# Latent attention in one layer of a three-block kernel: the product of values and probabilities as three short products over pairs of query tiles

## The chip, the cores and the metric

The kernel runs on one core of a Trainium2 chip. The metric is the device time of one execution in microseconds (us). All names of engines are those of the profile: PE multiplies, DVE is VectorE, ACT is ScalarE, POOL is GpSimd, SP is SyncE, which here issues DMAs.

## What is computed

The reference runs three blocks over 1024 latent tokens (and 256 context tokens in the first two). The change lies in the second one, multi-head latent attention, and there in what follows the queries, keys and values:

```python
def attend(qs):
    qn, qr = qs
    s = jnp.einsum('bqhd,bkhd->bhqk', qn, k_nope) + jnp.einsum('bqhr,bkr->bhqk', qr, k_rope)
    p = jax.nn.softmax(s.astype(jnp.float32), axis=-1).astype(v.dtype)
    return jnp.einsum('bhqk,bkhd->bqhd', p, v)
```

There are 8 heads, 1024 queries (8 tiles of 128) and 1280 keys (10 tiles of 128). A head has 128 plain and 64 rotated columns of queries and keys, and 128 columns of values. The result is multiplied by a gate z and goes into the output projection of the next stage.

## The kernel before, in words

Most products of the kernel are made from operands split in two: a high part (the float32 value rounded to the short type fp32r) and a low part (what the rounding left). `product` (line 56) multiplies high by high, high by low and low by high into one accumulator, three short matmuls with a weight load each (lines 60 to 62). The attention stage `phase_latent_attention` (from line 3072) does so for the scores, but multiplies probabilities by values in full float32, where the profile has two records for each matmul.

The stage works through 64 steps, one for each head and query tile, with s = 8 h + qt. Each engine has its own program, and semaphores order them. In step s:

- PE makes the scores of tile s into the tile `ps` (3 chunks of 512, 512 and 256 keys, five short matmuls each; the last two, lines 3155 and 3156, add the rotated columns), then turns the probabilities of tile s-1 with 10 transposes (line 3166) into `tr`, then multiplies the turned probabilities of tile s-2 by the values (10 float32 matmuls, line 3176) into `po`. `ps` and `tr` exist once: the scores of the next tile wait for the exponential of this one (`exps`), and the next transposes wait until ACT has copied `tr` (`turned_sb`).
- DVE takes the maximum over the first two chunks (line 3234) and the third (line 3236), negates it (line 3238), waits for the exponential, takes the reciprocal of the sum (line 3240), scales the probabilities (line 3242, `probs`), multiplies the output of tile s-2 by the gate (line 3249), and, at qt = 1, 3 and 5, makes the low part of the next head's k, q or rotated q (`split_lo`, line 3223).
- ACT makes the exponential with its sum (line 3202), copies the turned tile s-1 out of `tr` (line 3209), and, at qt = 1, 3 and 5, makes the high part of the next head's k, q or rotated q (`split_hi`, line 3185). At qt = 6 it makes the high part of the previous head's output (`high_part`, line 3189).
- SP loads k, q and rotated q of the next head as soon as the low parts of this one are made. POOL loads values and gate, and makes the low part of a finished head's output (`low_part`, line 3106).

The order on every engine is the order of its program, written out by hand. The end of a step in the DVE program (lines 3240 to 3251) reads:

```python
                        nc.vector.reciprocal(rc[:, b:b + 1], sm[:, b:b + 1]).then_inc(recs, 1)
                        ...
                        nc.vector.tensor_scalar(e[:, b], e[:, b], rc[:, b:b + 1], None, ALU.mult).then_inc(probs, 1)
                    ...
                        nc.vector.tensor_tensor(o, po[:, u % 2, 0:P], o, ALU.mult).then_inc(outs, 1)
                    if h + 1 < NH and qt in when:
                        split_lo(h + 1, when[qt])
```

The stage after it begins with the output projection `phase_odd_out`, which needs all of `mix`; a barrier of all engines lies between.

Of the kernel before, what the change touches and what calls it, by code (L numbers as in the profile page):

```python
# [3071 lines left out]
def phase_latent_attention(g, mix, ring):  # L3072
# [3 lines left out]
    NU = NH * NQ  # L3076
    CHUNK = [(0, BANK), (BANK, BANK), (2 * BANK, T - 2 * BANK)]
    k_loaded, q_loaded, r_loaded, kr_loaded = (g.sem(f"ma_{x}_loaded") for x in ("k", "q", "qr", "kr"))
    z_loaded = [g.sem(f"ma_z_loaded{j}") for j in range(2)]
    mix_hi, mix_lo = g.sem("ma_mix_hi"), g.sem("ma_mix_lo")  # L3080
    v_loaded = [g.sem(f"ma_v_loaded{j}") for j in range(2)]
    kr_hi, kr_lo = g.sem("ma_kr_hi"), g.sem("ma_kr_lo")
# [3 lines left out]
    turned, turned_sb, pv, outs = (g.sem(f"ma_{x}") for x in ("turned", "turned_sb", "pv", "out"))  # L3086
    both = (slice(0, 64), slice(64, 128))
    with ExitStack() as ctx:
        def sb(x, shape, dt=F32):
            return ctx.enter_context(nc.sbuf_tensor(f"ma_{x}", shape, dt))  # L3090
        k, q, qr, v = sb("k", [P, T]), sb("q", [P, LAT]), sb("qr", [P, LAT]), sb("v", [P, 2, NT, P])
        k_hi, k_lo = sb("k_hi", [P, 2, T], F32R), sb("k_lo", [P, 2, T], F32R)
        q_hi, q_lo = sb("q_hi", [P, 2, LAT], F32R), sb("q_lo", [P, 2, LAT], F32R)
        qr_hi, qr_lo = sb("qr_hi", [P, 2, LAT], F32R), sb("qr_lo", [P, 2, LAT], F32R)
        kr = sb("kr", [P, T], F32R)
        e, pt, out = sb("e", [P, 2, T]), sb("pt", [P, 2, T]), sb("out", [P, 2, LAT])
# [4 lines left out]
        splits = [(k, k_hi, k_lo, k_loaded, 16), (q, q_hi, q_lo, q_loaded, 16), (qr, qr_hi, qr_lo, r_loaded, 32)]  # L3101
        when = {1: 0, 3: 1, 5: 2}

        def low_part(pool, h):
            pool.wait_ge(mix_hi, h + 1)
            nc.gpsimd.tensor_tensor(mix[1][:, h], out[:, h % 2], mix[0][:, h].bitcast(F32), ALU.subtract).then_inc(mix_lo, 1)

        with nc.Block() as block:
            @block.sync
            def _(sp):  # L3110
                sp.dma_start(e[:, 0], g.krT[0]).then_inc(kr_loaded, 16)
                for h in range(NH):
                    if h:
                        sp.wait_ge(lo_done, 3 * h - 2)
                    sp.dma_start(k[:], g.knT[h]).then_inc(k_loaded, 16)
                    if h:
                        sp.wait_ge(lo_done, 3 * h - 1)
                    sp.dma_start(q[:], g.qnT[h]).then_inc(q_loaded, 16)
                    if h:
                        sp.wait_ge(lo_done, 3 * h)  # L3120
                    for r in both:
                        sp.dma_start(qr[r], g.qrT[h // 2, both[h % 2]]).then_inc(r_loaded, 16)
# [19 lines left out]
            def _(pe):  # L3142
                pe.wait_ge(kr_lo, 1)
                for s in range(NU + 2):
                    if s < NU:
                        h, qt = divmod(s, NQ)
                        j, qs = h % 2, slice(qt * P, qt * P + P)
                        if qt == 0:
                            pe.wait_ge(lo_done, 3 * h + 3)
                        if s:  # L3150
                            pe.wait_ge(exps, s)
                        for c, (o, n) in enumerate(CHUNK):
                            ks, d = slice(o, o + n), ps[:, o:o + n]
                            product(nc, d, (q_hi[:, j, qs], q_lo[:, j, qs]), (k_hi[:, j, ks], k_lo[:, j, ks]), True, False)
                            nc.tensor.matmul(d, qr_hi[:, j, qs], kr[:, ks], start=False, stop=False)
                            mm = nc.tensor.matmul(d, qr_lo[:, j, qs], kr[:, ks], start=False, stop=True)  # L3156
                            if c == 1:
                                mm.then_inc(most, 1)
                        mm.then_inc(scored, 1)
                    if 1 <= s <= NU:  # L3160
                        u = s - 1
                        pe.wait_ge(probs, u + 1)
                        if u:
                            pe.wait_ge(turned_sb, u)
                        for t in range(NT):
                            mm = nc.tensor.transpose(tr[:, t * P:t * P + P], e[:, u % 2, t * P:t * P + P], g.ident[:])
                        mm.then_inc(turned, 1)
                    if s >= 2:
                        u = s - 2
                        h = u // NQ  # L3170
                        pe.wait_ge(v_loaded[h % 2], 16 * (h // 2 + 1))
                        pe.wait_ge(turned_sb, u + 1)
                        if u >= 2:
                            pe.wait_ge(outs, u - 1)
                        for t in range(NT):
                            mm = nc.tensor.matmul(po[:, u % 2, 0:P], v[:, h % 2, t], pt[:, u % 2, t * P:t * P + P],  # L3176
                                                  start=t == 0, stop=t == NT - 1)
                        mm.then_inc(pv, 1)

            @block.scalar  # L3180
            def _(act):
                def split_hi(h, x):
                    raw, hi, lo, loaded, n = splits[x]
                    act.wait_ge(loaded, n * (h + 1))
                    nc.scalar.activation(hi[:, h % 2], raw[:], ACT.Copy).then_inc(hi_done, 1)

                def high_part(h):
                    act.wait_ge(outs, NQ * (h + 1))
                    nc.scalar.activation(mix[0][:, h], out[:, h % 2], ACT.Copy).then_inc(mix_hi, 1)

                act.wait_ge(kr_loaded, 16)
                nc.scalar.activation(kr[:], e[:, 0], ACT.Copy).then_inc(kr_hi, 1)
# [3 lines left out]
                for s in range(NU + 1):  # L3196
                    h, qt = divmod(s, NQ)
                    if s < NU:
                        act.wait_ge(negated, s + 1)
                        if s >= 2:  # L3200
                            act.wait_ge(turned, s - 1)
                        nc.scalar.activation(e[:, s % 2], ps[:, 0:T], ACT.Exp, bias=nm[:, s % 2:s % 2 + 1],  # L3202
                                             accum_out=sm[:, s % 2:s % 2 + 1]).then_inc(exps, 1)
                    if s >= 1:
                        u = s - 1
                        act.wait_ge(turned, u + 1)
                        if u >= 2:
# [11 lines left out]
            def _(dve):  # L3219
                def split_lo(h, x):  # L3220
                    raw, hi, lo, loaded, n = splits[x]
                    dve.wait_ge(hi_done, 3 * h + x + 1)
                    nc.vector.tensor_tensor(lo[:, h % 2], raw[:], hi[:, h % 2].bitcast(F32), ALU.subtract).then_inc(lo_done, 1)

                dve.wait_ge(kr_hi, 1)
                nc.vector.tensor_tensor(kr[64:128], e[64:128, 0], kr[64:128].bitcast(F32), ALU.subtract).then_inc(kr_lo, 1)
                for x in range(3):
                    split_lo(0, x)
                for s in range(NU + 2):
                    h, qt = divmod(s, NQ)  # L3230
                    b = s % 2
                    if s < NU:
# [5 lines left out]
                        nc.vector.tensor_scalar(nm[:, b:b + 1], mx[:, b, 0:1], mx[:, b, 1:2], -1.0, ALU.max, ALU.mult).then_inc(negated, 1)  # L3238
# [3 lines left out]
                        nc.vector.tensor_scalar(e[:, b], e[:, b], rc[:, b:b + 1], None, ALU.mult).then_inc(probs, 1)  # L3242
                    if s >= 2:
                        u = s - 2
                        o = out[:, u // NQ % 2, (u % NQ) * P:(u % NQ) * P + P]
                        dve.wait_ge(pv, u + 1)
                        if u % NQ == 0:
                            dve.wait_ge(z_loaded[u // NQ % 2], 16 * (u // NQ // 2 + 1))
# [557 lines left out]
def build(nc, ins, out, debug=None, upto=99):  # L3806
# [9 lines left out]
    with ExitStack() as ctx:  # L3816
# [71 lines left out]
        with ExitStack() as operands:  # L3888
            with ExitStack() as tiles:
                ring = open_ring(g, tiles, "second_ring", [g.ins["od_w_o"][m] for m in range(KD)] + rnn + qk2  # L3890
                                 + [out2[x, a] for x in (1, 0) for a in range(KD // 2)])
                with ExitStack() as streams:
                    with ExitStack() as x:
                        og = [x.enter_context(nc.sbuf_tensor(f"og_{part}", [P, KD, LAT], F32R, side="right")) for part in ("hi", "lo")]
                        phase_latent_attention(g, og, ring)
# [146 lines left out]
```

## Time and profile before

| what | value |
|---|---|
| median of 3 runs | 3335.54 us (3333.82 to 3340.45) |
| profiled execution, from its first to its last instruction (span) | 3326.8 us |
| median run less that span | 8.7 us |
| attention stage, first score matmul to last DVE multiplication | 1558.1 to 1970.6 us of the span |
| PE busy over the whole span | 3060.5 us (92%) |
| DVE busy | 2028.1 us (61%) |
| ACT busy | 1425.3 us (43%) |
| POOL busy | 458.5 us (14%) |

The page gives the profiled execution by its span alone; what lies around it is taken from the median run, 8.7 us longer. Times in the rows below are counted in us from the start of the span. An instruction's row gives its start, its duration, engine, line, what it writes and reads, and in brackets the idle time of its engine just before it with what ended that. A matmul's duration reaches over the start of the next one; the step from start to start is what a stream of them costs.

### The profile page before, as it was taken

The numbers are of one execution on the slowest core, as the hardware profiler recorded it, in microseconds if no ns is written. First come the engines' busy times: TensorE is split into PE (matmuls) and PEld (weight loads), VectorE is DVE, ScalarE is ACT, GpSimd is POOL, SyncE is SP. The second block draws the span as 40 slices with busy tenths as digits, with TensorE's granted clock in tenths as the row PEclk, the third lists the DMA queues.
The fourth block names the chain that finished last, engine by engine and source line by source line (L and its number), as shares of the span: only waits on it lengthen the run. The fifth ranks groups of instructions, "written<-read, shape, count | busy, mean of one in ns | idle before, by whom it ended". The sixth has DMA issues, their size and how long they took to land. (4 is left out here: it accounts for less than half of the span.)

```text
span 3326.8 us, 59664 instructions
## 1 busy us (share of the span) xinstructions
PE 3060.5 (92%) x25098; PEld 2545.2 (77%) x25098; DVE 2028.1 (61%) x2955; ACT 1425.3 (43%) x2147; POOL 458.5 (14%) x349
## 2 busy tenths in 40 slices
PE   7999999688887999797999999999798799999999
PEld 5878878577776779565999987777666588888887
DVE  6746446466675623353555534666454788888887
ACT  4434433233332333364444432443465545545443
POOL 0122121121111222200000012312111000000000
PEclk9999999789998999998999999999899899999999
DMA  8432232532314211325111114112310222221853
GB/s 304 147 133 73 86 133 97 123 73 67 67 35 156 80 51 70 123 95 179 49 59 56 37 52 149 51 50 97 140 52 26 93 80 81 89 83 70 310 165 127
DMA packets 204841, 333.18 MB, mean 100 GB/s; under 512 B 73760, under 2 KB 137376, under 8 KB 201120
## 3 DMA queue, kind: packets, MB, share of 16 engines
q1 hardware_dynamic: 181248, 244.56, 22.2%
q0 software_dynamic: 22464, 84.42, 7.5%
q8 instruction: 201, 3.29, 0.4%
q14 instruction: 64, 0.52, 0.1%
q10 hardware_dynamic: 864, 0.38, 0.0%
HBM read 238.48 MB, written 90.83 MB: 99 GB/s over the span
## 5 line engine op out<-in xcount | busy, mean ns | idle before, releaser
L60 PE MATMUL ev_ps<-h_hi,even_ring_hi 128*128 128x512 f32 (+1 forms) x792 | 288.0, 364 | 1.3 <-DVE late_area L808 1.3
L60 PE MATMUL ff_ps<-ff_op,ff_w_hi 128*128 128x512 f32 x672 | 263.1, 392 | 21.2 <-DVE ff_w_lo L3635 18.2
L62 PE MATMUL ev_ps<-h_hi,even_ring_lo 128*128 128x512 f32 (+1 forms) x792 | 280.4, 354 | 0.0
L61 PE MATMUL ev_ps<-h_lo,even_ring_hi 128*128 128x512 f32 (+1 forms) x792 | 280.4, 354 | 0.0
L62 PE MATMUL ff_ps<-ff_op,ff_w_lo 128*128 128x512 f32 x672 | 262.4, 390 | 0.0
L61 PE MATMUL ff_ps<-ff_op,ff_w_hi 128*128 128x512 f32 x672 | 262.4, 390 | 0.0
L60 PEld LDWEIGHTS ev_ps<-h_hi,even_ring_hi 128*128 128x128 f32 x792 | 149.6, 189 | 39.9 <-issue 19.6
L3202 ACT ACTIVATE ma_e<-ma_s,ma_nm 128x1280 f32<-128x1280 f32 x64 | 84.9, 1327 | 216.7 <-DVE ma_nm L3238 216.7
L61 PEld LDWEIGHTS ev_ps<-h_lo,even_ring_hi 128*128 128x128 f32 x792 | 149.7, 189 | 21.7 <-issue 1.7
L62 PEld LDWEIGHTS ev_ps<-h_hi,even_ring_lo 128*128 128x128 f32 x792 | 149.6, 189 | 21.2
L60 PEld LDWEIGHTS ff_ps<-ff_op,ff_w_hi 128*128 128x128 f32 x672 | 126.8, 189 | 48.5 <-DVE ff_w_lo L3635 22.0
L3176 PE MATMUL ma_o<-ma_pt,ma_v 128*128 128x128 f32 x1280 | 153.2, 275 | 0.0
L105 POOL TENSOR_TENSOR even_ring_lo<-even_ring_raw,even_ring_hi 128x1024 fp32r<-128x1024 f32 x33 | 93.7, 2838 | 415.4 <-ACT even_ring_hi L100 415.4
L3176 PEld LDWEIGHTS ma_o<-ma_pt,ma_v 128*128 128x128 f32 x1280 | 147.9, 192 | 0.0
L62 PEld LDWEIGHTS ff_ps<-ff_op,ff_w_lo 128*128 128x128 f32 x672 | 126.7, 189 | 26.7
L61 PEld LDWEIGHTS ff_ps<-ff_op,ff_w_hi 128*128 128x128 f32 x672 | 126.8, 189 | 26.5 <-issue 0.2
L60 PE MATMUL ff_ps<-ff_w_hi 128*128 128x512 f32 x336 | 131.2, 390 | 2.3 <-DVE ff_w_lo L3715 1.8
L62 PE MATMUL ff_ps<-ff_w_hi,ff_w_lo 128*128 128x512 f32 x336 | 130.8, 389 | 0.0
L61 PE MATMUL ff_ps<-ff_w_lo,ff_w_hi 128*128 128x512 f32 x336 | 130.7, 389 | 0.0
L105 POOL TENSOR_TENSOR second_ring_lo<-second_ring_raw,second_ring_hi 128x1024 fp32r<-128x1024 f32 x32 | 80.0, 2499 | 350.5 <-ACT second_ring_hi L100 350.5
L3668 DVE SCALAR_TENSOR_TENSOR h<-h,cols 128x1023 f32<-128x1023 f32 x96 | 122.4, 1276 | 0.5 <-ACT h L3532 0.4
L3234 DVE TENSOR_REDUCE ma_mx<-ma_s 128x1 f32<-128x1024 f32 x64 | 78.2, 1222 | 70.2 <-PE ma_s L3156 70.2
(582 smaller groups left out, 8261.9 us busy)
## 6 DMA issues: line engine op xcount, KB each, us to landing
w_up_raw<-in_w_up SPq DMA_DIRECT2D x48, 512.0 KB, 4.4
w_up_raw<-in_w_down SPq DMA_DIRECT2D x34, 512.0 KB, 5.0
even_ring_raw<-in_ev_w_in POOLq DMA_DIRECT2D x33, 512.0 KB, 3.8
late_area<-in_ada_w SPq DMA_DIRECT2D x32, 512.0 KB, 5.0
ffn_mid<-h POOLq DMA_DIRECT2D x24, 512.0 KB, 2.9
ff_mem<-ffn_mid SPq DMA_DIRECT2D x24, 512.0 KB, 11.1
ar<-late_area SPq DMA_DIRECT2D x8, 1280.0 KB, 5.2
bk<-late_area SPq DMA_DIRECT2D x8, 1280.0 KB, 7.1
```

The source lines that it names most:

```text
L60: nc.tensor.matmul(out, w_hi, x_hi, start=start, stop=False, skip_group_check=resumed)
L61: nc.tensor.matmul(out, w_hi, x_lo, start=False, stop=False, skip_group_check=resumed)
L62: return nc.tensor.matmul(out, w_lo, x_hi, start=False, stop=stop, skip_group_check=resumed)
L105: nc.gpsimd.tensor_tensor(ring.lo[:, a % 2], ring.w[:], ring.hi[:, a % 2].bitcast(F32), ALU.subtract).then_inc(ring.lo_done, 1)
L3176: mm = nc.tensor.matmul(po[:, u % 2, 0:P], v[:, h % 2, t], pt[:, u % 2, t * P:t * P + P], start=t == 0, stop=t == NT - 1)
L3202: nc.scalar.activation(e[:, s % 2], ps[:, 0:T], ACT.Exp, bias=nm[:, s % 2:s % 2 + 1], accum_out=sm[:, s % 2:s % 2 + 1]).then_inc(exps, 1)
L3234: nc.vector.tensor_reduce(mx[:, b, 0:1], ps[:, 0:2 * BANK], AX, ALU.max).then_inc(maxed, 1)
L3668: stt(out=a[:, i:LAT], in0=rows[x_][:, 0:LAT - i], scalar=col(g, "conv_ffn_w", 48 * (2 - i) + at), in1=a[:, i:LAT], op0=ALU.mult, op1=ALU. ...
```

## The change

The values and the turned probabilities are split into high and low parts, and the turned probabilities of two query tiles lie side by side (256 columns), so that `product` serves 256 queries at once: 10 key tiles x 3 short matmuls of 256 columns for each pair of tiles. PE does half of a pair (5 key tiles) in each step. Where the splits come from:

- turned probabilities: ACT's copy out of `tr` becomes the high part (`pt_hi`), and DVE subtracts it from `tr` for the low part (`pt_lo`), as the last thing of each step. PE's next transposes and its products wait for that (`pt_low`).
- values: ACT makes the high part at qt = 7 of the head before (`high_values`), POOL the low part.
- the DVE program is reordered: multiplication by the gate (now 256 columns, every second step) and `split_lo` stand ahead of the wait for the exponential.

Low parts of k, q and values overwrite the raw data, k and q are loaded into two buffers, the rotated query's high and low parts lie in one operand (high in partitions 0 to 63, low in 64 to 127) in a free half of the weight ring, the rotated key is kept as two operands, and the gated output lies where the output's low part will be written.

The diff, cut to its core:

```diff
-            nc.gpsimd.tensor_tensor(mix[1][:, h], out[:, h % 2], mix[0][:, h].bitcast(F32), ALU.subtract).then_inc(mix_lo, 1)
+            nc.gpsimd.tensor_tensor(mix[1][:, h], out[:, h], mix[0][:, h].bitcast(F32), ALU.subtract).then_inc(mix_lo, 1)
...
             def _(sp):
                 sp.dma_start(e[:, 0], g.krT[0]).then_inc(kr_loaded, 16)
                 for h in range(NH):
-                    if h:
-                        sp.wait_ge(lo_done, 3 * h - 2)
-                    sp.dma_start(k[:], g.knT[h]).then_inc(k_loaded, 16)
-                    if h:
-                        sp.wait_ge(lo_done, 3 * h - 1)
-                    sp.dma_start(q[:], g.qnT[h]).then_inc(q_loaded, 16)
+                    if h >= 2:
+                        sp.wait_ge(scored, NQ * (h - 1))
+                    sp.dma_start(k[:, h % 2], g.knT[h]).then_inc(k_loaded[h % 2], 16)
+                    sp.dma_start(q[:, h % 2], g.qnT[h]).then_inc(q_loaded[h % 2], 16)
...
             def _(pool):
                 pool.wait_ge(r_loaded, 32)
                 for h in range(NH):
                     if h >= 2:
-                        pool.wait_ge(pv, NQ * (h - 1))
+                        pool.wait_ge(pv, GH * (h - 1))
                     pool.dma_start(v[:, h % 2], g.vD[:, :, P * h:P * h + P]).then_inc(v_loaded[h % 2], 16)
+                    pool.dma_start(out[:, h], g.zoT[h]).then_inc(z_loaded[h % 2], 16)
+                    pool.wait_ge(v_high, h + 1)
+                    nc.gpsimd.tensor_tensor(v_lo[:, h % 2], v[:, h % 2], v_hi[:, h % 2].bitcast(F32), ALU.subtract).then_inc(v_low, 1)
                     if h >= 2:
                         low_part(pool, h - 2)
-                        pool.wait_ge(mix_lo, h - 1)
-                    pool.dma_start(out[:, h % 2], g.zoT[h]).then_inc(z_loaded[h % 2], 16)
...
+                def turn(u):
+                    pe.wait_ge(probs, u + 1)
+                    if u:
+                        pe.wait_ge(pt_low, u)
+                    for t in range(NT):
+                        mm = nc.tensor.transpose(tr[:, t * P:t * P + P], e[:, u % 2, t * P:t * P + P], g.ident[:])
+                    mm.then_inc(turned, 1)
+
+                def values(i, x):
+                    h = i // GH
+                    if x == 0:
+                        pe.wait_ge(v_low, h + 1)
+                        pe.wait_ge(pt_low, 2 * i + 2)
+                        if i >= 2:
+                            pe.wait_ge(outs, i - 1)
+                    for t in HALVES[x]:
+                        mm = product(nc, po[:, i % 2, 0:PAIR], (v_hi[:, h % 2, t], v_lo[:, h % 2, t]), (pt_hi[:, i % 2, t], pt_lo[:, i % 2, t]),
+                                     t == 0, t == NT - 1)
+                    if x == 1:
+                        mm.then_inc(pv, 1)
...
-                for s in range(NU + 2):
+                for s in range(NU + 3):
                     if s < NU:
...
+                        score(s)
                     if 1 <= s <= NU:
...
+                        turn(s - 1)
+                    if s >= 3:
+                        values((s - 3) // 2, (s - 3) % 2)
...
             def _(act):
...
+                    if s == 0:
+                        high_values(0)
                     if s >= 1:
                         u = s - 1
                         act.wait_ge(turned, u + 1)
-                        if u >= 2:
-                            act.wait_ge(pv, u - 1)
-                        nc.scalar.activation(pt[:, u % 2], tr[:, 0:T], ACT.Copy).then_inc(turned_sb, 1)
+                        if u >= 4 and u % 2 == 0:
+                            act.wait_ge(pv, u // 2 - 1)
+                        A(beside(pt_hi, u), turned_rows, ACT.Copy).then_inc(pt_high, 1)
                     if h + 1 < NH and qt in when:
                         split_hi(h + 1, when[qt])
+                    if h + 1 < NH and qt == 7:
+                        high_values(h + 1)
                     if 1 <= h < NH and qt == 6:
                         high_part(h - 1)
...
             def _(dve):
...
-                        nc.vector.tensor_scalar(nm[:, b:b + 1], mx[:, b, 0:1], mx[:, b, 1:2], -1.0, ALU.max, ALU.mult).then_inc(negated, 1)
+                        ts(nm[:, b:b + 1], mx[:, b, 0:1], mx[:, b, 1:2], -1.0, ALU.max, ALU.mult).then_inc(negated, 1)
+                    if s >= 5 and s % 2 == 1:
+                        evacuate((s - 5) // 2)
+                    if h + 1 < NH and qt in when:
+                        split_lo(h + 1, when[qt])
+                    if s < NU:
                         dve.wait_ge(exps, s + 1)
                         nc.vector.reciprocal(rc[:, b:b + 1], sm[:, b:b + 1]).then_inc(recs, 1)
                         dve.wait_ge(recs, s + 1)
-                        nc.vector.tensor_scalar(e[:, b], e[:, b], rc[:, b:b + 1], None, ALU.mult).then_inc(probs, 1)
-                    if s >= 2:
-                        u = s - 2
-                        o = out[:, u // NQ % 2, (u % NQ) * P:(u % NQ) * P + P]
-                        dve.wait_ge(pv, u + 1)
...
-                        nc.vector.tensor_tensor(o, po[:, u % 2, 0:P], o, ALU.mult).then_inc(outs, 1)
-                    if h + 1 < NH and qt in when:
-                        split_lo(h + 1, when[qt])
-
+                        ts(e[:, b], e[:, b], rc[:, b:b + 1], None, ALU.mult).then_inc(probs, 1)
+                    if 1 <= s <= NU:
+                        u = s - 1
+                        dve.wait_ge(pt_high, u + 1)
+                        tt(beside(pt_lo, u), turned_rows, beside(pt_hi, u).bitcast(F32), ALU.subtract).then_inc(pt_low, 1)
```

`beside(pt, u)` is the half of 128 columns that tile u has in its pair, `HALVES` are key tiles 0 to 4 and 5 to 9, `GH` is 4, the pairs of a head.

## Rows read from the trace of the kernel before

**Rows 1.** Windows: length, busy us of each engine (instructions), granted clock, DMA share, GB/s.

```profile
1600.00:1950.00 350.00, 348.98 (x2509) 323.52 (x2508) 191.18 (x354) 166.86 (x193) 26.87 (x21) 1.00 0.16 49
```

**Rows 2.** Timeline of ACT: the exponentials of steps 1 and 63.

```profile
1572.15 1.33 ACT L3202 ACTIVATE ma_e<-ma_s,ma_nm 128x1280 f32<-128x1280 f32 x1 [6.07 <-DVE ma_nm L3238]
...
1961.78 1.33 ACT L3202 ACTIVATE ma_e<-ma_s,ma_nm 128x1280 f32<-128x1280 f32 x1 [2.74 <-DVE ma_nm L3238]
```

**Rows 3.** Timeline of one step that holds a split of q.

```profile
1630.92 0.50 PE L60 MATMUL ma_s<-ma_k_hi,ma_q_hi 128*128 128x512 f32 x1 [0.17 <-ACT ma_e L3202]
...
1633.32 0.28 PE L60 MATMUL ma_s<-ma_k_hi,ma_q_hi 128*128 128x256 f32 x1
...
1633.52 1.23 DVE L3234 TENSOR_REDUCE ma_mx<-ma_s 128x1 f32<-128x1024 f32 x1 [1.34 <-PE ma_s L3156]
...
1633.92 1.25 PE L3166 MATMUL ma_tr<-ident_sb,ma_e 128*128 128x128 f32 x10
...
1635.01 2.40 PE L3176 MATMUL ma_o<-ma_pt,ma_v 128*128 128x128 f32 x20
...
1635.36 1.33 ACT L3202 ACTIVATE ma_e<-ma_s,ma_nm 128x1280 f32<-128x1280 f32 x1 [3.36 <-DVE ma_nm L3238]
...
1636.68 1.23 ACT L3209 ACTIVATE ma_pt<-ma_tr 128x1280 f32<-128x1280 f32 x1
...
1637.16 0.48 PE L60 MATMUL ma_s<-ma_k_hi,ma_q_hi 128*128 128x512 f32 x1
...
1637.80 1.06 ACT L3185 ACTIVATE ma_q_hi<-ma_q 128x1024 fp32r<-128x1024 f32 x1
...
1638.88 1.23 DVE L3223 TENSOR_TENSOR ma_q_lo<-ma_q,ma_q_hi 128x1024 fp32r<-128x1024 f32 x1 [0.79 <-ACT ma_q_hi L3185]
...
1640.03 1.22 DVE L3234 TENSOR_REDUCE ma_mx<-ma_s 128x1 f32<-128x1024 f32 x1
```

**Rows 4.** Timeline of ACT and DVE in the step ahead of it, with a split of k.

```profile
1622.46 1.33 ACT L3202 ACTIVATE ma_e<-ma_s,ma_nm 128x1280 f32<-128x1280 f32 x1 [3.68 <-DVE ma_nm L3238]
...
1623.78 1.23 ACT L3209 ACTIVATE ma_pt<-ma_tr 128x1280 f32<-128x1280 f32 x1
1623.91 0.16 DVE L3240 RECIPROCAL ma_rec<-ma_sum 128x1 f32<-128x1 f32 x1 [1.49 <-ACT ma_e L3202]
1624.11 0.89 DVE L3242 TENSOR_SCALAR ma_e<-ma_e,ma_rec 128x1280 f32<-128x1280 f32 x1
...
1624.90 1.27 ACT L3185 ACTIVATE ma_k_hi<-ma_k 128x1280 fp32r<-128x1280 f32 x1
1624.91 0.28 DVE L3249 TENSOR_TENSOR ma_out<-ma_o,ma_out 128x128 f32<-128x128 f32 x1
...
1626.20 1.49 DVE L3223 TENSOR_TENSOR ma_k_lo<-ma_k,ma_k_hi 128x1280 fp32r<-128x1280 f32 x1 [1.01 <-ACT ma_k_hi L3185]
...
1627.61 1.22 DVE L3234 TENSOR_REDUCE ma_mx<-ma_s 128x1 f32<-128x1024 f32 x1
...
1628.75 0.41 DVE L3236 TENSOR_REDUCE ma_mx<-ma_s 128x1 f32<-128x256 f32 x1
...
1629.44 1.33 ACT L3202 ACTIVATE ma_e<-ma_s,ma_nm 128x1280 f32<-128x1280 f32 x1 [3.27 <-DVE ma_nm L3238]
```

**Rows 5.** Timeline of POOL: a ring split in the first stage, the attention stage's last instruction.

```profile
74.05 2.39 POOL L105 TENSOR_TENSOR even_ring_lo<-even_ring_raw,even_ring_hi 128x1024 fp32r<-128x1024 f32 x1 [31.80 <-ACT even_ring_hi L100]
...
1971.72 2.34 POOL L3106 TENSOR_TENSOR og_lo<-ma_out,og_hi 128x1024 fp32r<-128x1024 f32 x1 [10.22 <-ACT og_hi L3189]
```

**Rows 6.** One line by itself, DVE's scaling in the first stage: ns min/median/max.

```profile
L674 DVE TENSOR_SCALAR x_rows<-x_rows,mod x24: 405/534/2652, 60.3 to 82.4; 128x512 f32<-128x512 f32 x16, 128x256 f32<-128x256 f32 x8
```

**Rows 7.** Windows, each from the start of a pause of PE on.

```profile
1563.40:1571.80 8.40, 5.72 (x26) 4.73 (x25) 3.66 (x7) 1.42 (x2) 0.00 (x0) 0.80 0.75 194
2190.50:2201.20 10.70, 7.03 (x47) 6.99 (x47) 4.21 (x4) 9.21 (x11) 0.00 (x0) 0.84 0.17 61
2646.60:2656.50 9.90, 6.95 (x31) 5.66 (x31) 9.45 (x14) 6.07 (x10) 0.00 (x0) 1.00 0.25 96
```

More of the change, by code:

```diff
@@ L3071, in phase_latent_attention @@
 @phase
-def phase_latent_attention(g, mix, ring):
+def phase_latent_attention(g, mix, rows, ring):
     nc = g.nc
     NH, NQ, NT = 8, LAT // P, T // P
-    NU = NH * NQ
+    NU, PAIR = NH * NQ, 2 * P
+    NG, GH = NU // 2, NQ // 2
     CHUNK = [(0, BANK), (BANK, BANK), (2 * BANK, T - 2 * BANK)]
-    k_loaded, q_loaded, r_loaded, kr_loaded = (g.sem(f"ma_{x}_loaded") for x in ("k", "q", "qr", "kr"))
+    HALVES = [range(0, NT // 2), range(NT // 2, NT)]
+    r_loaded, kr_loaded = (g.sem(f"ma_{x}_loaded") for x in ("qr", "kr"))
+    k_loaded, q_loaded = ([g.sem(f"ma_{x}_loaded{j}") for j in range(2)] for x in ("k", "q"))
     z_loaded = [g.sem(f"ma_z_loaded{j}") for j in range(2)]
@@ L3090, in sb, with raw_and_low @@
             return ctx.enter_context(nc.sbuf_tensor(f"ma_{x}", shape, dt))
[L3091 to L3096, printed above, removed]
+        def raw_and_low(x, shape):
+            with nc.sbuf_tensor(f"ma_{x}", shape, F32) as raw:
+                pass
+            return raw, sb(f"{x}_lo", shape, F32R)
+        (k, k_lo), (q, q_lo), (v, v_lo) = (raw_and_low(*x) for x in (("k", [P, 2, T]), ("q", [P, 2, LAT]), ("v", [P, 2, NT, P])))
+        k_hi, q_hi, v_hi = sb("k_hi", [P, 2, T], F32R), sb("q_hi", [P, 2, LAT], F32R), sb("v_hi", [P, 2, NT, P], F32R)
+        kr = [sb(f"kr_{x}", [P, T], F32R) for x in ("hi", "lo")]
+        pt_hi, pt_lo = sb("pt_hi", [P, 2, NT, PAIR], F32R), sb("pt_lo", [P, 2, NT, PAIR], F32R)
+        e = sb("e", [P, 2, T])
         mx, nm, sm, rc = sb("mx", [P, 2, 2]), sb("nm", [P, 2]), sb("sum", [P, 2]), sb("rec", [P, 2])
@@ L3100, in phase_latent_attention @@
         po = ctx.enter_context(nc.psum_tensor("ma_o", [P, 2, BANK], F32))
-        splits = [(k, k_hi, k_lo, k_loaded, 16), (q, q_hi, q_lo, q_loaded, 16), (qr, qr_hi, qr_lo, r_loaded, 32)]
+        qr = [x[:, 1].rearrange("p k m -> p (k m)") for x in (ring.hi, ring.lo)]
+        qr_raw, out = rows[0][:, NH - 1], rows[1]
         when = {1: 0, 3: 1, 5: 2}
+        turned_rows = tr[:, 0:T].rearrange("p (t c) -> p t c", c=P)
+        beside = lambda pt, u: pt[:, u // 2 % 2, :, P * (u % 2):P * (u % 2) + P]
         def low_part(pool, h):
             pool.wait_ge(mix_hi, h + 1)
-            nc.gpsimd.tensor_tensor(mix[1][:, h], out[:, h % 2], mix[0][:, h].bitcast(F32), ALU.subtract).then_inc(mix_lo, 1)
+            nc.gpsimd.tensor_tensor(mix[1][:, h], out[:, h], mix[0][:, h].bitcast(F32), ALU.subtract).then_inc(mix_lo, 1)
         with nc.Block() as block:
@@ L3142, in _, with score @@
             def _(pe):
+                def score(u):
+                    h, qt = divmod(u, NQ)
+                    j, qs = h % 2, slice(qt * P, qt * P + P)
+                    if qt == 0:
+                        pe.wait_ge(lo_done, 3 * h + 3)
+                    if u:
+                        pe.wait_ge(exps, u)
+                    for c, (o, n) in enumerate(CHUNK):
+                        ks, d = slice(o, o + n), ps[:, o:o + n]
+                        product(nc, d, (q_hi[:, j, qs], q_lo[:, j, qs]), (k_hi[:, j, ks], k_lo[:, j, ks]), True, False)
+                        nc.tensor.matmul(d, qr[j][:, qs], kr[0][:, ks], start=False, stop=False)
+                        mm = nc.tensor.matmul(d, qr[j][:, qs], kr[1][:, ks], start=False, stop=True)
+                        if c == 1:
+                            mm.then_inc(most, 1)
+                    mm.then_inc(scored, 1)
@@ L3187, in high_part, with high_values @@
+                def high_values(h):
+                    act.wait_ge(v_loaded[h % 2], 16 * (h // 2 + 1))
+                    A(v_hi[:, h % 2], v[:, h % 2], ACT.Copy).then_inc(v_high, 1)
                 def high_part(h):
-                    act.wait_ge(outs, NQ * (h + 1))
-                    nc.scalar.activation(mix[0][:, h], out[:, h % 2], ACT.Copy).then_inc(mix_hi, 1)
+                    act.wait_ge(outs, GH * (h + 1))
+                    A(mix[0][:, h], out[:, h], ACT.Copy).then_inc(mix_hi, 1)
@@ L3893, in build @@
                     with ExitStack() as x:
-                        og = [x.enter_context(nc.sbuf_tensor(f"og_{part}", [P, KD, LAT], F32R, side="right")) for part in ("hi", "lo")]
-                        phase_latent_attention(g, og, ring)
+                        og, rows = [], []
+                        for part in ("hi", "lo"):
+                            with nc.sbuf_tensor(f"og_{part}_rows", [P, KD, LAT], F32, side="right") as row:
+                                rows.append(row)
+                            og.append(x.enter_context(nc.sbuf_tensor(f"og_{part}", [P, KD, LAT], F32R, side="right")))
+                        phase_latent_attention(g, og, rows, ring)
                         xs = pair(streams, "xs2", [P, KD, LAT])
```

80 lines of the change are left out of this document (34 added, 46 removed).

## The prediction, made before the changed kernel ran

> **What bounds the kernel now.** I read the table of windows first, for the stage that the change touches: over 350 us of it PE is busy for 348.98 us at a granted clock of 1.00 [rows 1]. PE is the bound there. Next the timeline, for the length of a step. From the exponential of step 1 to that of step 63 it takes 389.6 us, 62 steps of 6.28 us [rows 2]. One step on PE: 3.00 us from the first score matmul to the transposes, 1.09 us to the products with the values, 2.15 us to the next step's scores, 6.24 us together [rows 3]. Nearly every step is that long, so PE's list is what sets the pace.
>
> Right behind PE comes a loop that goes through all three engines, since the score tile exists once. Call E the start of a step's exponential. The next scores start at E + 1.48, the maximum over the first two chunks 2.60 us later, the next exponential 1.84 us after that [rows 3, 4]. That makes 5.92 us, and the reader can see it bind: PE waited 0.17 us for the exponential ahead of one step [rows 3]. So whatever PE saves, a step can win 0.32 us and no more.
>
> **PE's part of the change.** The 20 records with values (2.15 us) become 15 short matmuls of 256 columns in each step. Five such matmuls of the third score chunk take 0.60 us, from 1633.32 to the transposes at 1633.92 [rows 3]: 0.12 us each, 1.80 us for 15. PE's list falls to 3.00 + 1.09 + 1.80 = 5.89 us, just under the loop's 5.92.
>
> **DVE's added subtraction.** `pt_lo` covers 1280 columns, one input in PSUM. Not in the trace; from below it is bounded by the maximum, which reads 1024 columns of PSUM and steps on in 1.14 us (1.43 for 1280), and the same subtraction of 1280 columns from SBUF steps on in 1.41 [rows 4]. I take 1.41; strided writing could add some tenths. It can start when ACT's copy is done: copy at E + 1.32, 1.23 us long, handover 0.03 as between k's two halves, so E + 2.58 [rows 4]. DVE is free at E + 3.99, and the next maximum is due at 1.48 + 2.60 = E + 4.08. In a plain step it is hidden with 0.09 us to spare; its cover is the score product, and without that each tenth would cost 0.1 x 62 = 6 us.
>
> **The split moved ahead of the exponential's wait.** In the kernel before, `split_lo` ends the DVE step, and its wait for ACT's high part (1.01 us for k, 0.79 for q [rows 3, 4]) has nothing urgent behind it. Now it stands before the wait for the exponential, but ACT's program is as it was: exponential, copy of `tr`, then the high part. So DVE waits for a result that ACT makes after the exponential and the copy, and behind the waiting instruction stand the reciprocal, the scaling (for which PE's transposes wait), `pt_lo` (for which they wait too) and the next step's maximum (for which ACT waits). Step by step, all from [rows 3, 4]:
> - k (qt = 1): high part at E + 1.32 + 1.12 = 2.44, low part 1.30 later at 3.74, reciprocal 1.41 later at 5.15, scaling 0.20 later at 5.35, `pt_lo` 0.80 later at 6.15, next maximum 1.41 later at 7.56, next exponential at E + 9.40.
> - q (qt = 3): high part at 2.44, low part 1.08 later at 3.52, reciprocal 1.15 later at 4.67, scaling 4.87, `pt_lo` 5.67, maximum 7.08, next exponential at E + 8.92. The rotated q (qt = 5) has as many columns: the same.
>
> Seven heads have a successor to split for. 7 x 9.40 + 14 x 8.92 + 41 x 5.92 = 433.4 us for the 62 steps against 389.6: **+43.8 us**. The 41 plain steps give back 0.36 each against the mean, the 21 steps with a split lose 2.6 to 3.1.
>
> **TensorE's clock in those pauses.** In a step with a split PE ends its scores at E + 4.48 and can turn only when `pt_lo` is through: E + 7.7 (k) or 7.2 (q), a pause of 3.2 or 2.7 us. The trace has three pauses of that kind: behind 2.7 us (8.40 less 5.72) and 3.7 us the granted clock averaged 0.80 and 0.84, a loss of 1.7 us each (8.40 x 0.20, 10.70 x 0.16); behind 2.9 us it stayed at 1.00 [rows 7]. So two in three fall to the lower level, 1.2 GHz, for a while. PE's list after a pause ends 2.89 us later, 0.3 us ahead of the next scores, so a fall costs 1.7 - 0.3 = 1.4 us: 14 x 1.4 = **+20 us**. Bounds: none (0), and all 21 with twice the loss (21 x 3.1 = 65).
>
> **POOL beside DVE.** POOL gets the low part of the values (1280 columns: 2.34 x 1.25 = 2.9 us by the last row of [rows 5]) and the output's low part (2.34) directly behind it. It is released by ACT's high part in qt = 7, at E + 3.8, so the second runs from E + 6.7 to 9.1, over the next step's scaling, due at 5.92 + 1.65 = E + 7.57. A scaling that began while POOL ran (74.05 to 76.44) took up to 2.65 us, with a median of 0.53 [rows 5, 6]: it waited for POOL's end. Here that is 1.5 us in six heads: **+9 us**; bounds 0 and, if POOL's first instruction also held the maxima, 9 + 7 x 2.9 = 29.
>
> The Trainium skill ("SBUF — State Buffer", "Who interferes with whom") says that VectorE and GpSimd share one pair of ports as an exclusive lock, that a `tensor_scalar` in a two-port mode needs it, and that an instruction with at most one SBUF input outside those modes does not. The scaling at 74 us agrees. By that rule maxima and `pt_lo` are never held, and the upper bound of 29 us would come down to 9; by the rows alone it stays.
>
> **The end.** Before, the last instruction of the stage ends at 1974.06, E + 12.28 for step 63 [rows 2, 5]. Now: `pt_lo` of tile 62 ends at E + 4.07, transposes (1.25) at 5.4, copy (1.23) at 6.6, `pt_lo` (1.49) at 8.15, 30 short matmuls (3.60) at 11.8, then multiplication, high part (1.06) and low part (2.34), with handovers 3.9: E + 15.7, **+3.5 us**.
>
> **At nothing.** `high_values` runs in ACT's 3 us of idle time before an exponential (3.27 to 3.68 [rows 3, 4]); without that cover 1.3 us x 7. The gated multiplication fills part of the 1.49 us that DVE waits for the exponential [rows 4]; it has the whole of a longer wait in steps with a split. SP's new wait for the scores of the head before last comes two steps ahead of ACT's need; behind it only q and rotated q are queued, needed two and four steps later still. POOL's wait for the high values has the next loads behind it, a head early. The rotated operands keep their number of matmuls and columns.
>
> **Sum.** 43.8 + 20 + 9 + 3.5 = +76 us on the profiled execution: span 3326.8 to 3403. The median run is 8.7 us above that span, so I say 3411 us, 2.3% slower.
>
> **Rivals.**
> - *The clock holds* (pauses too short or too scattered): +76 - 20 = 56, and 47 if POOL holds nothing either: 3383 to 3392 us. For it: the pause of 2.9 us that cost nothing. Chance 0.22.
> - *The clock stays low longer*: +43.8 + 9 + 3.5 + up to 65: up to 3457 us. For it: pauses come every second step in five of eight. Against it: PE is busy right after each. Chance 0.13.
> - *The wait on the split does not bind* and the kernel gets faster. One mechanism: ACT finishes the high part before DVE asks, in the 3.3 to 3.7 us that it idles before each exponential [rows 3, 4]. Then 62 x 5.92 = 367.0, less 389.6 is -22.6, with the end and POOL -10: 3325 us, or 3316 without POOL. It decides if DVE's idle time before `split_lo` is under some 0.5 us. Against it: ACT's list puts the high part behind the exponential of the same step, and that one needs this step's maximum. Chance 0.07.
> - *Half and half*: the waits cost about what the plain steps win, 3335 us, within what can be told from no change (0.2%, 6.7 us). It needs waits of 1 us instead of 3. Chance 0.04.
>
> The forecast itself gets 0.54. Range 3377 to 3445: the lower end is the clock holding, POOL holding nothing, and 0.1 us a step less than summed; the upper end takes all 21 falls (+10), two tenths a step for a slower `pt_lo` (+12) and the first 11 us of a longer low level. Slower by over 0.2%: 0.54 + 0.22 + 0.13 = 0.89; same 0.04; faster 0.07.
>
> **What would show it.** Right: `split_lo` with an idle time of some 3.2 us (q) to 3.4 us (k) on DVE ended by ACT, 21 steps of about 9 us between exponentials at qt = 1, 3 and 5, the others near 5.9; PE waiting 3 us for `pt_lo` ahead of the transposes behind them, with a lower granted clock. The rows of the new product should step on in 0.12 us. It is wrong if the steps with a split are not longer than the others, if plain steps stay at 6.2 us, or if the granted clock over the stage stays at 1.00.

## The result, and the profile after

The changed kernel takes 3410.05 us (median of 4 runs, 3408.98 to 3414.92), the kernel before 3334.68 us beside it (4 runs, 3327.26 to 3340.45). The ratio is 1.0224, with a 95% interval from 1.0207 to 1.0242: slower by 75 us. The span of the profiled execution is 3407.2 us, against 3326.8.

First the table of windows for the stretch of [rows 1] (same columns), in the changed kernel:

```profile
1600.00:1950.00 350.00, 297.61 (x1871) 269.12 (x1870) 232.56 (x320) 148.68 (x169) 39.37 (x23) 0.95 0.15 47
```

PE was busy for 348.98 of 350 us before and is for 297.61 now; the granted clock fell from 1.00 to 0.95. PE has less to do and waits. The list of waits says for whom, for the same stretch (who waited for whom: us in total, times, longest):

```profile
PE ma_tr L3173 <- DVE ma_pt_lo L3300: 52.3, 22, 3.1
...
DVE ma_k_lo L3264 <- ACT ma_k_hi L3212: 20.7, 6, 3.4
DVE ma_q_lo L3264 <- ACT ma_q_hi L3212: 16.1, 5, 3.2
...
DVE second_ring_lo L3261 <- ACT second_ring_lo L3208: 9.7, 3, 3.2
DVE second_ring_hi L3261 <- ACT second_ring_hi L3208: 9.7, 3, 3.2
```

The last two are the rotated query, which now lies in the weight ring. Each of DVE's waits here is over 3 us; before, the two shown were 1.01 (k) and 0.79 us (q) [rows 3, 4]. The timeline of a step with a split of k, the counterpart of [rows 4], shows how one leads to the next:

```profile
1815.33 1.33 ACT L3233 ACTIVATE ma_e<-ma_s,ma_nm 128x1280 f32<-128x1280 f32 x1 [4.42 <-DVE ma_nm L3287]
...
1816.64 1.23 ACT L3241 ACTIVATE ma_pt_hi<-ma_tr 128x1280 fp32r<-128x1280 f32 x1
...
1817.77 1.27 ACT L3212 ACTIVATE ma_k_hi<-ma_k 128x1280 fp32r<-128x1280 f32 x1
...
1819.07 1.49 DVE L3264 TENSOR_TENSOR ma_k_lo<-ma_k,ma_k_hi 128x1280 fp32r<-128x1280 f32 x1 [3.44 <-ACT ma_k_hi L3212]
...
1820.47 0.16 DVE L3294 RECIPROCAL ma_rec<-ma_sum 128x1 f32<-128x1 f32 x1
1820.67 0.89 DVE L3296 TENSOR_SCALAR ma_e<-ma_e,ma_rec 128x1280 f32<-128x1280 f32 x1
1821.47 1.48 DVE L3300 TENSOR_TENSOR ma_pt_lo<-ma_tr,ma_pt_hi 128x1280 fp32r<-128x1280 f32 x1
1822.87 1.22 DVE L3283 TENSOR_REDUCE ma_mx<-ma_s 128x1 f32<-128x1024 f32 x1
...
1823.10 1.67 PE L3173 MATMUL ma_tr<-ident_sb,ma_e 128*128 128x128 f32 x10 [3.12 <-DVE ma_pt_lo L3300]
...
1824.70 1.33 ACT L3233 ACTIVATE ma_e<-ma_s,ma_nm 128x1280 f32<-128x1280 f32 x1 [5.67 <-DVE ma_nm L3287]
```

DVE stands for 3.44 us before a subtraction that nobody needs yet, as the scores of the next head are the first to read it. The sum that the reciprocal reads could have been read 2.3 us before the subtraction began (exponential at 1815.33, plus the 1.45 us of [rows 4], is 1816.78). Reciprocal, scaling, `pt_lo` and the next maximum follow without a gap, and PE had paused for 3.12 us when it could turn. From exponential to exponential it takes 9.37 us.

For all kernels of this study, step times worked out from the starts of the exponentials in each trace, in us (means; "behind" are the 21 steps that follow a split, with the number of them over 6.5 us in brackets; "head" is the step at qt = 0 of heads 2 to 7; "end" runs from the last exponential to the next stage's first product):

```
                     k     q     rot. q behind     head  plain  62 steps  end
before               6.98  6.50  6.50   5.95 (0)   6.23  6.24   389.6     14.7
changed              9.37  8.89  9.01   6.72 (13)  6.96  5.95   457.1     19.7
e1_split_last        7.22  6.96  7.20   5.92 (0)   6.95  5.94   398.8     19.4
e2_high_first        5.92  5.91  5.91   5.91 (0)   6.94  5.96   373.4     18.8
e3_low_part_first    9.37  8.89  9.01   6.62 (11)  5.93  5.94   448.6     19.3
e4_filled            9.37  8.89  9.01   6.00 (1)   6.96  5.94   441.8     18.8
e5_both              5.93  5.93  5.93   5.93 (0)   5.92  5.93   367.6     19.1
e6_one_product       5.91  5.92  5.91   5.91 (0)   5.91  5.95   367.1     17.4
e7_both_and_end      5.91  5.91  5.91   5.91 (0)   5.91  5.95   367.0     18.8
e8_half_low          5.92  5.91  5.91   5.91 (0)   5.91  5.95   367.1     15.0
```

The stage, from its first score product to the next stage's first product, grew by 72.1 us (418.35 to 490.43): 67.4 in the 62 steps, 5.0 at the end, the rest at the start. The span grew by 80.4; the other 8.3 us lie ahead of the stage (2.3) and behind it (6.0), in code that the change leaves alone. In the ten profiled executions the part ahead scatters from 1552.8 to 1564.6 us and the part behind from 1349.8 to 1358.0, so nothing is read into them.

### The profile page after: what moved, and what is told of

The parts are those of the page before. It is cut to its first block and busy times, and to the rows that moved or that the text cites. A ratio compares the mean times of both kernels' runs of the same rounds, so it can differ in the third digit from the quotient of the medians.

```text
span 3407.2 us, 59016 instructions
## 1 busy us (share of the span) xinstructions
PE 3073.8 (90%) x24778; PEld 2546.5 (75%) x24778; DVE 2125.4 (62%) x2987; ACT 1434.4 (42%) x2155; POOL 483.2 (14%) x357
## 5 line engine op out<-in xcount | busy, mean ns | idle before, releaser
L3173 PE MATMUL ma_tr<-ident_sb,ma_e 128*128 128x128 f32 x640 | 89.0, 291 | 66.9 <-DVE ma_pt_lo L3300 66.9
L3173 PEld LDWEIGHTS ma_tr<-ident_sb,ma_e 128*128 128x128 f32 x640 | 76.1, 148 | 71.7 <-issue 71.7
L60 PE MATMUL oi_ps<-xs_hi,odd_ring_hi 128*128 128x342 f32 (+2 forms) x336 | 111.4, 331 | 0.0
```

The lines of the kernel that those rows point to most:

```text
L60: nc.tensor.matmul(out, w_hi, x_hi, start=start, stop=False, skip_group_check=resumed)
```

## The experiments

All kernels start from the changed one. A ratio is against the kernel before on the same chip, with its 95% interval.

**e1: the low part back to the end of the DVE step.**

```diff
-                    if h + 1 < NH and qt in when:
-                        split_lo(h + 1, when[qt])
                     if s < NU:
                         dve.wait_ge(exps, s + 1)
...
                         tt(beside(pt_lo, u), turned_rows, beside(pt_hi, u).bitcast(F32), ALU.subtract).then_inc(pt_low, 1)
+                    if h + 1 < NH and qt in when:
+                        split_lo(h + 1, when[qt])
```

> One part undone: the low part of k, q or rotated q stands at the end of the DVE step again, behind the scaling and the new subtraction. If the order of the wait is what costs (the theory), no step waits 3 us for ACT any more: steps with a split come to 7.2 (k) and 7.0 us (q), because the subtraction now delays the next maximum, plain steps stay at 5.92, pauses of PE ahead of the transposes fall under 1.5 us and the granted clock over the stage rises above 0.98. 62 steps: about 397 us instead of 457, so some 3350 us, 0.3 to 0.6% above the kernel before. If DVE simply has too much work with the added subtraction (the rival), moving an instruction inside its list changes little: 3400 us or more.

Ratio 1.0046 (1.0031 to 1.0061). The 62 steps take 398.8 us where 397 were expected; steps with a split 7.22, 6.96 and 7.20. The waits of PE for `pt_lo`, from 1600 to 1950 us:

```profile
PE ma_tr L3173 <- DVE ma_pt_lo L3298: 4.3, 6, 0.7
```

52.3 us of waiting became 4.3, and the granted clock of that part is 1.00. DVE does the same work in both kernels, so its amount of work doesn't explain the loss: the place of the wait does, with 58 us, what it costs through the clock (17 us, see e4) included.

**e2: the high part ahead of the exponential.**

```diff
                 for s in range(NU + 1):
                     h, qt = divmod(s, NQ)
+                    if h + 1 < NH and qt in when:
+                        split_hi(h + 1, when[qt])
                     if s < NU:
                         act.wait_ge(negated, s + 1)
...
-                    if h + 1 < NH and qt in when:
-                        split_hi(h + 1, when[qt])
```

> ACT makes the high part of k, q or rotated q ahead of the exponential of the same step, in the time in which it idles; DVE's list is left as changed. Theory: DVE's wait ahead of the low part falls from 3.4 us to under 0.2 us, steps with a split take 5.9 to 6.1 us, no pauses, so 62 steps in about 375 us (6 of them POOL's hold on the scaling): 3328 us, 0.1 to 0.4% under the kernel before. If DVE's amount of work is the bound (the rival), it stays above 3390 us.

Ratio 0.9965 (0.995 to 0.9981); 62 steps in 373.4 us. DVE's list is that of the changed kernel, word for word, and its groups now read (1560 to 1960 us; busy, mean ns, then idle time before them):

```profile
L3264 DVE TENSOR_TENSOR ma_k_lo<-ma_k,ma_k_hi 128x1280 fp32r<-128x1280 f32 x7 | 10.4, 1481 | 0.0
L3264 DVE TENSOR_TENSOR ma_q_lo<-ma_q,ma_q_hi 128x1024 fp32r<-128x1024 f32 x7 | 8.5, 1215 | 0.0
```

No idle time is left before a low part, and a step with a split costs as much as any other. The place that the change gave `split_lo` on DVE was a good one; ACT's list had not been turned with it.

**e3: POOL's low part of the output first.**

```diff
                     pool.dma_start(out[:, h], g.zoT[h]).then_inc(z_loaded[h % 2], 16)
+                    if h >= 2:
+                        low_part(pool, h - 2)
                     pool.wait_ge(v_high, h + 1)
                     nc.gpsimd.tensor_tensor(v_lo[:, h % 2], v[:, h % 2], v_hi[:, h % 2].bitcast(F32), ALU.subtract).then_inc(v_low, 1)
-                    if h >= 2:
-                        low_part(pool, h - 2)
```

> Only POOL's list is changed: the low part of a finished head's output comes ahead of the wait for the high part of the values instead of behind the low part of the values. Theory: the scaling at qt = 0 no longer waits for POOL, it takes 0.89 us in all 64 steps (now up to 2.2 us in six), and the six steps of 6.97 us become 5.92: 3404 us, 6 us less than the changed kernel. Rival, that these steps are long for another reason (the first scores of a head): no change, 3410 us.

Ratio 1.0188 (1.0169 to 1.0207). In the changed kernel the scaling at qt = 0 begins while POOL works, as the timeline of both shows:

```profile
1806.20 2.93 POOL L3141 TENSOR_TENSOR ma_v_lo<-ma_v,ma_v_hi 128x1280 fp32r<-128x1280 f32 x1 [37.08 <-ACT ma_v_hi L3216]
...
1806.52 1.22 DVE L3283 TENSOR_REDUCE ma_mx<-ma_s 128x1 f32<-128x1024 f32 x1
...
1809.10 2.40 POOL L3116 TENSOR_TENSOR og_lo<-og_lo_rows,og_hi 128x1024 fp32r<-128x1024 f32 x1
...
1810.01 2.17 DVE L3296 TENSOR_SCALAR ma_e<-ma_e,ma_rec 128x1280 f32<-128x1280 f32 x1
```

It ends at 1812.18, 0.68 us behind POOL. The scaling by itself (ns min/median/max), in the changed kernel and then in e3:

```profile
L3296 DVE TENSOR_SCALAR ma_e<-ma_e,ma_rec x64: 885/886/2173, 1568.4 to 2032.8; 128x1280 f32<-128x1280 f32 x64
```

```profile
L3296 DVE TENSOR_SCALAR ma_e<-ma_e,ma_rec x64: 885/886/889, 1566.4 to 2022.9; 128x1280 f32<-128x1280 f32 x64
```

The six steps of 6.96 us became 5.93, 6.2 us in all, which is what was expected of POOL. The 62 steps lost 8.5; two long steps fewer behind the splits (11, not 13) fit the other 2.3. The time alone would not carry this, as the interval of the ratio touches that of the changed kernel; the length of the scaling does. The maximum, which began at 1806.52 beside POOL's first instruction, took 1.22 us as ever: POOL held the scaling and not the maximum. The Trainium skill ("SBUF — State Buffer", "Who interferes with whom") says that a `tensor_scalar` can run in a mode with two ports and then contends with GpSimd, and that a `tensor_reduce` on trn2 never does. The trace agrees with both, at 2.17 instead of 0.89 us and at 1.22 us.

**e4: the pauses filled.** The added matmuls start sums in the bank in which the sums of the values stand open, so the values' sums are not those of the reference; the instructions that the other engines execute are unchanged.

```diff
                         score(s)
+                    if 1 <= s <= NU and (s - 1) // NQ + 1 < NH and (s - 1) % NQ in when:
+                        for _ in range(20):
+                            nc.tensor.matmul(po[:, (s - 4) // 2 % 2, PAIR:BANK], q_hi[:, s // NQ % 2, 0:P], k_hi[:, s // NQ % 2, 0:PAIR], start=True, stop=True,
+                                             skip_group_check=True)
```

> Twenty more short matmuls of 256 columns, into columns that nothing reads, stand in PE's list in the pause behind the scores of the step that follows a split (2.4 us of 2.7 to 3.2). They do nothing for the result. Theory: PE no longer pauses long enough for the granted clock to fall, so the 13 steps of 7.2 us behind a split become 5.92, the split steps stay at 8.9 to 9.4 us, granted clock of the stage 0.99: 16 us less than the changed kernel, 3394 us, though PE does more work. Rival, that these steps are long because PE's list starts late behind the pause and not because of the clock: no change or slower, 3410 us or more.

Ratio 1.0161 (1.014 to 1.0183). The windows for 1600 to 1950 us:

```profile
1600.00:1950.00 350.00, 337.99 (x2307) 306.46 (x2306) 241.03 (x334) 154.46 (x176) 40.65 (x23) 1.00 0.16 50
```

PE does 420 matmuls more in the stage, the granted clock is 1.00, and 12 of the 13 long steps are gone: 15.3 us off the 62 steps, for 16 expected. The one left is step 2, where PE has no values to multiply yet: it stands idle again, for 1.79 us, ahead of the next scores, and the granted clock is 0.59 in the 2 us from 1580 on. Steps with a split stay as they were (9.37, 8.89, 9.01). So the long steps behind the splits are the clock's, and the splits' own length isn't. In the changed kernel the windows around the step shown above read:

```profile
1822.00:1827.00 5.00, 3.90 (x22) 3.93 (x23) 3.44 (x6) 2.30 (x3) 0.00 (x0) 0.69 0.02 5
1827.00:1831.90 4.90, 4.90 (x34) 4.50 (x34) 3.57 (x6) 0.29 (x2) 1.55 (x2) 0.97 0.41 129
```

PE's pause ends at 1823.10; the mean of 0.69 says that more than half of those 5 us passed at the lower level (1.2 GHz), and 5.00 x 0.31 + 4.90 x 0.03 = 1.7 us of PE's time are lost. The clock is 1.00 while PE stands, 0.93 from 1823 to 1824 and 0.50 from 1824 to 1827: here it falls only when PE works again. The next step takes 7.16 us instead of 5.92.

Read in the same way, the trace of the changed kernel ties all 21 steps to the clock. Behind 13 of the pauses the granted clock is 0.60 (step 2) or 0.78 (twelve) up to 1 us ahead of the next exponential, and the step takes 7.15 to 7.49 us; behind the other 8 it is 1.00, and the step takes 5.91 or 5.92. The length of the pause does not tell the two apart: the clock falls behind 5 of the 7 pauses for k (3.12 to 3.14 us), 4 of the 7 for q (2.65 to 2.67) and 4 of the 7 for the rotated q (2.77 or 2.78). What decides is not shown.

**e5: both mends (e2 and e3 together).**

> Both mends together: ACT's high part of k, q and rotated q ahead of the exponential, and POOL's low part of the output ahead of the wait for the values. Theory: all 62 steps at 5.92 us, 367 to 368 us, granted clock 1.00 until the end of the stage; against the kernel before that is -22 in the steps and +4 at the end, -18 us or 0.5% faster. Rival, that the mends share one gain: no faster than with the high part first alone (0.35%).

Ratio 0.9957 (0.9943 to 0.9971), 0.43% faster than the kernel before and the change as it might have been. By time alone it can't be told from e2, as the intervals overlap; by the trace the gains add up: 373.4 us for the 62 steps became 367.6, every step between 5.91 and 5.97.

**e6 and e8: what sets 5.92 us.** On top of e5, e6 leaves out the two products of values with a low part, and e8 also makes `pt_lo`, unread there, for five key tiles of ten.

```diff
-                        mm = product(nc, po[:, i % 2, 0:PAIR], (v_hi[:, h % 2, t], v_lo[:, h % 2, t]), (pt_hi[:, i % 2, t], pt_lo[:, i % 2, t]),
-                                     t == 0, t == NT - 1)
+                        mm = nc.tensor.matmul(po[:, i % 2, 0:PAIR], v_hi[:, h % 2, t], pt_hi[:, i % 2, t], start=t == 0, stop=t == NT - 1)
```

> On top of both mends, only the high parts of values and probabilities are multiplied: the two products with a low part are left out, everything that makes the low parts stays. PE's list falls from 5.89 to some 4.7 us a step. Theory, that the loop through scores, maximum and exponential sets a step: steps stay at 5.9 us (some 366 us for 62), only the end gets shorter by 2 to 3 us. Rival, that PE's list still sets them: 5.2 us a step or less, 40 us off the 62.

> As with one product, and the low part of the turned probabilities, which nothing reads here, is made for the first five of ten key tiles only, so that DVE has 0.67 us less in every step. Theory (the loop through the one score tile): steps stay at 5.9 us. Rival, that DVE's list (maximum, scaling, subtraction, next maximum) sets the step as tightly: they fall under 5.7 us.

Ratios 0.994 (0.9919 to 0.9961) and 0.9949 (0.9931 to 0.9967). The windows from 1600 to 1900 us, of e5, e6 and e8 in this order:

```profile
1600.00:1900.00 300.00, 300.00 (x2030) 274.01 (x2029) 247.00 (x347) 160.72 (x182) 45.70 (x26) 1.00 0.19 59
```

```profile
1600.00:1900.00 300.00, 245.78 (x1527) 214.23 (x1525) 248.22 (x349) 160.04 (x183) 47.08 (x26) 1.00 0.19 60
```

```profile
1600.00:1900.00 300.00, 244.72 (x1523) 213.46 (x1522) 215.14 (x350) 160.46 (x183) 43.61 (x24) 1.00 0.19 58
```

In e5 PE is busy for all of 300 us, and it looks like the bound. Yet with 54 us less on PE, and with 33 us less on DVE as well, the 62 steps take 367.1 us both times, so both rivals fall. That the loop through the one score tile is what is left can be read from the waits of e8 over the same 300 us (51 steps; us in total, times, longest):

```profile
ACT ma_e L3234 <- DVE ma_nm L3286: 140.0, 51, 3.4
...
PE ma_s L60 <- ACT ma_e L3234: 55.3, 51, 1.2
...
DVE ma_mx L3282 <- PE ma_s L3163: 34.3, 51, 0.7
```

In every step the scores wait for the exponential, the maximum for the scores, and the exponential for the maximum: each engine of the loop stands idle until the one before it is done. A PE that is 100% busy in e5 is one of two that are just in time. The end of e6 became 1.7 us shorter (19.1 to 17.4), a little less than the 2 to 3 expected.

**e7: the pause at the end filled.**

```diff
+                    if s == NU:
+                        pe.wait_ge(exps, NU)
+                        for _ in range(20):
+                            nc.tensor.matmul(ps[:, 0:PAIR], q_hi[:, 1, 0:P], k_hi[:, 1, 0:PAIR], start=True, stop=True)
                     if 1 <= s <= NU:
                         turn(s - 1)
```

> Both mends, and twenty more short matmuls in PE's list behind the last exponential, into the score tile that nothing reads any more, in the pause of 2.6 us ahead of the last transposes. Theory: the last ten transposes run at full clock (1.25 us instead of 2.25) and the time from the last exponential to the next stage's first product falls from 18.8 to 19.7 us to about 17.5; the steps stay as with both mends. Rival: the end is long by its instructions alone, no change.

A miss: the end takes 18.8 us, not 17.5. The 2.25 us for the last transposes come from the changed kernel; in e5, on which e7 builds, they took 1.28 us already, and the clock fell only behind them (0.98 from 1944 to 1946 us, 0.50 to 1948, 0.67 to 1950), which the filling mends by 0.3 us. The last transposes on PE and the last instruction on POOL, in the changed kernel and then in e7:

```profile
2035.34 2.25 PE L3173 MATMUL ma_tr<-ident_sb,ma_e 128*128 128x128 f32 x10 [2.63 <-DVE ma_pt_lo L3300]
...
2045.94 2.34 POOL L3116 TENSOR_TENSOR og_lo<-og_lo_rows,og_hi 128x1024 fp32r<-128x1024 f32 x1 [14.79 <-ACT og_hi L3220]
```

```profile
1941.31 1.28 PE L3173 MATMUL ma_tr<-ident_sb,ma_e 128*128 128x128 f32 x10
...
1950.95 2.34 POOL L3116 TENSOR_TENSOR og_lo<-og_lo_rows,og_hi 128x1024 fp32r<-128x1024 f32 x1 [13.81 <-ACT og_hi L3224]
```

From the last exponential (2031.13 and 1937.09) to POOL's end it is 17.15 and 16.20 us: 1 us of the changed kernel's end is the clock's, the rest is its instructions. In e2 and e4 nothing fills the pause, 2.62 us there too; the transposes take 1.28 us, and the end is 18.8 us as well: this pause need not lower the clock either. The ratio 0.9935 (0.9917 to 0.9953) overlaps that of e5; the 0.3 us of difference in the end is too little to be seen in it.

## Why the prediction held, and where its terms were off

3411 us were predicted, 3410 measured, and the sum is closer than its terms. Within the stage 76 us were summed and 72.1 came: splits and plain steps 0.7 above the sum, the clock 3.2 and POOL 2.8 below it, the end 1.5 above. The difference to the measured 75 us lies in parts of the kernel that the change doesn't touch and that scatter by as much, so that the two times meet within 1 us is luck.

- *Plain steps.* Summed at 5.92 us by the loop through the score tile; 5.95 in the mean, 5.92 to 5.99. That the loop and not PE's 5.89 us sets them was argued from 0.03 us of difference; e6 and e8 show it. The short matmuls of the new product step on in 0.12 us as summed (1590.69, 1590.81, 1590.92 us), and `pt_lo` in 1.40 where 1.41 was taken, so its strided writing added nothing.
- *The split ahead of the exponential's wait.* Summed at 9.40, 8.92 and 8.92 us; 9.37, 8.89 and 9.01. Without clock and POOL the 62 steps were to take 433.4 us; 457.1 less the clock's 16.8 and POOL's 6.2 is 434.1. e1 and e2 show the cause, one from DVE's side and one from ACT's.
- *Clock.* 14 falls at 1.4 us (20 us) were charged; there were 13 of 1.3 us, 16.8 us over the 5.92 of a plain step. The mechanism is shown by e4. Two pauses in three was a guess from three rows [rows 7], and a lucky one: which pauses fall differs from trace to trace (13 in the changed kernel, 11 in e3, behind as many pauses), and their length doesn't decide it.
- *POOL beside DVE.* Oversized: 1.5 us a head, 9 in all, against 1.03 and 6.2. The scaling grew by 1.28 us, since it ended only 0.68 us after POOL let go and not its whole 0.89. Of that, 0.25 us went into DVE's short idle times ahead of `pt_lo` and of the next maximum (0.94 and 1.51 us from start to start in e5, 0.80 and 1.40 where DVE has no time to spare). The mechanism is shown by e3.
- *The end.* Undersized: 3.5 us predicted (15.7 less 12.28 is 3.4), 5.0 measured. The sum ran at full clock; 1 us of the miss is the low clock behind the pause of 2.63 us ahead of the last transposes, a pause that the prediction's own clock term should have covered. The other 0.5 us stays open.
- *At nothing.* `high_values`, the wider multiplication by the gate, the loads: no waits of theirs appear among those above. The seven steps at qt = 7, which hold `high_values`, take 5.95 to 5.99 us, 0.3 us over 5.92 in all; no run looks at why.

Of the rivals, the one in which the clock holds is what e4 brings about; by itself it did not come. Nor did a clock that stays low for longer: a fall cost 1.3 us and not up to 3.1. Half and half needed waits of 1 us; they were 3.2 to 3.8. The faster one named the right point: DVE's idle time before `split_lo` decides, and with under 0.5 us there (0.0 in e2) the kernel is faster, by 0.35%.

## What to carry to other kernels

When an instruction moves ahead of a wait on one engine, look up where its producer stands in the other engine's list: here the consumer moved ahead of the exponential and the producer stayed behind it, and a subtraction that nobody needed for at least two steps held up the whole loop. Moving the producer too turned 2.2% slower into 0.35% faster. Before splitting a product to make PE faster, work out the next loop behind PE: it left 0.32 us of 6.24 to win, and neither fewer matmuls nor a shorter DVE list won more. A pause of 2.65 to 3.14 us on PE came with a step 3.0 to 3.5 us longer and, in 13 cases of 21, cost another 1.3 us in the step after it through the clock.

## What the runs showed that was not expected

The split of the rotated q was summed like that of q, as both have 1024 columns, and takes 0.12 us more. In DVE's timeline of the changed kernel, first q and then the rotated q:

```profile
1835.39 1.22 DVE L3264 TENSOR_TENSOR ma_q_lo<-ma_q,ma_q_hi 128x1024 fp32r<-128x1024 f32 x1 [3.23 <-ACT ma_q_hi L3212]
1836.53 0.15 DVE L3294 RECIPROCAL ma_rec<-ma_sum 128x1 f32<-128x1 f32 x1
...
1850.20 1.22 DVE L3261 TENSOR_TENSOR second_ring_lo<-og_hi_rows,second_ring_lo 64x1024 fp32r<-64x1024 f32 x1 [3.23 <-ACT second_ring_lo L3208]
1851.45 0.17 DVE L3294 RECIPROCAL ma_rec<-ma_sum 128x1 f32<-128x1 f32 x1
```

Both last 1.22 us, but behind q the reciprocal begins 1.14 us after it, before its end, and behind the rotated q 1.25 us after it, just past its end. The rotated q's low part lies in partitions 64 to 127. The kernel before makes it over all 128 partitions, from 0 on, and there the next instruction begins 1.14 us after it, as behind q:

```profile
1651.36 1.23 DVE L3223 TENSOR_TENSOR ma_qr_lo<-ma_qr,ma_qr_hi 128x1024 fp32r<-128x1024 f32 x1 [0.79 <-ACT ma_qr_hi L3185]
1652.50 1.22 DVE L3234 TENSOR_REDUCE ma_mx<-ma_s 128x1 f32<-128x1024 f32 x1
```

The Trainium skill ("VectorE: DVE Perf Modes", "Two Vector instructions with no wait between them") gives a model by which a Vector instruction starts only when every earlier one has finished, if its output or an input starts in another group of 32 partitions than the last output or input in that memory. The trace agrees: 1.25 us in all seven heads, 0.11 more than behind q. It is not proof, as the instruction behind it in the kernel before is another, and no run here moves the partitions alone.
